# Reordered ScalarE and VectorE jobs, and attention scores in alternating pieces of 128 columns

**Trace summary.** How to read it: one execution, slowest core, us unless ns; L and a number is a source line. 1 busy time by engine, 2 the same in 40 slices (tenths; PEclk the granted TensorE clock), 3 DMA queues, 4 the chain that set the end, 5 groups by cost and what they waited for, 6 DMA issues and landing times.

```text
span 2002.0 us, 28095 instructions
## 1 busy us (share of the span) xinstructions
PE 1888.2 (94%) x11846; PEld 1341.4 (67%) x11846; DVE 693.8 (35%) x1639; ACT 561.2 (28%) x1163; POOL 287.7 (14%) x240
## 2 busy tenths in 40 slices
PE   6999999999999998999999999999998999999997
PEld 5887777777777676788875666555555655556554
DVE  4331222543856658711151222213222222222222
ACT  5322232323444444432321221212112121211211
POOL 2433433433000003355200000000000000000000
PEclk9999999999999999999999999999999999999999
DMA  9452322324222213145469999999999999999994
GB/s 288 124 161 75 79 79 69 84 64 95 43 58 59 53 44 126 43 140 187 147 282 415 429 417 427 426 428 428 426 426 427 420 422 420 422 424 410 427 427 184
DMA packets 175661, 505.88 MB, mean 253 GB/s; under 512 B 52642, under 2 KB 135970, under 8 KB 148906
## 3 DMA queue, kind: packets, MB, share of 16 engines
q1 hardware_dynamic: 173226, 495.63, 64.7%
q0 software_dynamic: 2304, 8.39, 1.0%
HBM read 495.85 MB, written 16.53 MB: 256 GB/s over the span
## 4 chain that ended last, share of the span: by engine, by line
PE 91%; issue 3%; DVE 3%; ACT 2%; DMA 1%; POOL 0%; SPq 0%; POOLq 0%; ACTq 0%; DVEq 0%
PE banks L916 25%; PE banks L1310 19%; PE banks L1340 12%; PE banks L1070 9%; PE banks L1283 6%; PE banks L1311 3%; PE banks L1230 3%; PE banks L1022 2%; PE banks L1003 2%; PE banks L1050 2%; PE banks L1231 1%; PE banks L965 1%; PE banks L1150 1%; PE banks L1010 1%; PE banks L1324 0%
## 5 line engine op out<-in xcount | busy, mean ns | idle before, releaser
L916 PE MATMUL banks<-ht_rounded,ring_rounded 128*128 128x512 f32 x1056 | 361.2, 396 | 4.9 <-ACT at_region L1453 4.9
L916 PEld LDWEIGHTS banks<-ht_rounded,ring_rounded 128*128 128x128 f32 x1056 | 196.8, 189 | 58.9 <-issue 14.2
L1311 PE MATMUL banks<-at_region,ht_region 128*64 128x256 f32 x896 | 200.1, 382 | 0.0
L1310 PE MATMUL banks<-at_region,ht_region 128*64 128x256 f32 x864 | 192.9, 382 | 6.0 <-issue 6.0
L804 POOL TENSOR_TENSOR ring_rounded<-ring_region,ring_rounded 128x512 fp32r<-128x512 f32 x100 | 127.2, 1304 | 469.9 <-ACT ring_rounded L1392 469.9
L2126 DVE TENSOR_TENSOR ring_region<-ring_region,banks 64x256 f32<-64x256 f32 x64 | 27.1, 423 | 381.3 <-ACT ring_region L1644 381.2
L1310 PEld LDWEIGHTS banks<-at_region,ht_region 128*64 128x64 f32 x864 | 118.5, 138 | 58.6 <-issue 19.1
L804 POOL TENSOR_TENSOR ring_rounded<-ring_region,at_rounded 128x512 fp32r<-128x512 f32 (+1 forms) x100 | 126.6, 1298 | 203.9 <-ACT at_rounded L1392 203.9
L1644 ACT ACTIVATE ring_region<-banks 64x256 f32<-64x256 f32 x64 | 24.2, 378 | 457.1 <-PE banks L1311 457.1
L916 PE MATMUL banks<-ht_rounded,at_rounded 128*128 128x512 f32 x352 | 143.9, 409 | 5.6 <-ACT at_region L1453 4.9
L1310 PE MATMUL banks<-x_region,ht_region 128*64 128x256 f32 x608 | 136.2, 383 | 2.6 <-issue 2.6
(11 more groups left out here) (290 smaller groups left out, 3390.5 us busy)
## 6 DMA issues: line engine op xcount, KB each, us to landing
at_region<-in_w_gate SPq DMA_DIRECT2D x27, 2048.0 KB, 21.1
at_region<-in_w_up SPq DMA_DIRECT2D x27, 2048.0 KB, 19.9
at_region<-in_w_down SPq DMA_DIRECT2D x27, 2048.0 KB, 23.2
x_region<-in_w_gate SPq DMA_DIRECT2D x19, 2048.0 KB, 21.8
ring_region<-in_w_in SPq DMA_DIRECT2D x36, 1024.0 KB, 6.0
x_region<-in_w_up SPq DMA_DIRECT2D x18, 2048.0 KB, 18.9
x_region<-in_w_down SPq DMA_DIRECT2D x17, 2048.0 KB, 25.2
ring_region<-in_w_down SPq DMA_DIRECT2D x10, 2048.0 KB, 23.2
```

The costliest lines, as they stand in the source:

```text
L916: ins = mm(out, w[:, k, 0:width], h[:, k, :], start=k == 0 and i == 0, stop=k == KT - 1 and i == 2)
L1310: mm(PJ[0:CAP, 0:D_EXPERT], x, gate[j], start=j == 0, stop=j == KT - 1)
L1311: ins = mm(PJ[CAP:2 * CAP, 0:D_EXPERT], x, up[j], start=j == 0, stop=j == KT - 1)
```

**Old kernel.**

| | us |
|---|---|
| median of 3 runs | 2003.47 |
| lowest, highest | 2003.39, 2005.43 |
| span of the profiled execution | 2002.0 |
| TensorE busy (matmul) | 1888.2 (94%) |
| VectorE busy | 693.8 (35%) |
| ScalarE busy | 561.2 (28%) |
| GpSimd busy | 287.7 (14%) |

**Reference program.**

```python
h = rms_norm(x, ln1[l])
proj = h @ w_in[l]
(a_q, a_k, a_v, b_q, b_k, b_v, b_f, c_q, c_kc, c_vc, c_ks, c_vs, c_kw, c_vw, c_g) = jnp.split(proj, split_points, axis=-1)
...
def block(i):                                   # forgetting attention; blocks of 128 queries
    ...
    s = (jnp.einsum('bqhd,bkhd->bhqk', qb, k).astype(jnp.float32) * scale
         + cq[..., :, None] - c[..., None, :])
    p = masked_softmax(s, mask)
    return jnp.einsum('bhqk,bkhd->bqhd', p.astype(v.dtype), v)
...
mix = jnp.concatenate([o_a.reshape(B, S, -1), o_b.reshape(B, S, -1), o_c], axis=-1)
x = x + mix @ w_out[l]
h = rms_norm(x, ln2[l])
x = x + hier_moe(h, router_group_w[l], router_group_b[l], router_expert_w[l],
                 router_expert_b[l], w_gate[l], w_up[l], w_down[l])
return rms_norm(x, ln_f)
```

**Change tried.** On TensorE the scores of a step are issued in pieces of 128 key columns that alternate between the two heads; `scores(2)` comes after `fill(0, 0)`. On ScalarE the rounding of a finished tile's successor is put in a list and done later in the step, after `exps(n + 2)`, or after `after_fill(n, 1)` where the tile that it serves begins by then. On VectorE `row_max(n + 2)` comes first in a step, and where a tile of keys ends, `normalise(n + 1)` comes before its `take_out` and before `copy_pT(n)`.

```diff
+BEGINS = {tile: (n, half) for n in range(len(ALL)) for half in range(2) for tile, lo, hi, _ in FILL[n][half] if lo == 0}
...
-                for half in range(2):
-                    rows = slice(half * HD, (half + 1) * HD)
-                    cols = slice(qb * P, (qb + 1) * P)
-                    if kind == "cmp":
-                        for p2 in range(2):
+                cols = slice(qb * P, (qb + 1) * P)
+                W = (qb + 1) * P
+                if kind == "cmp":
+                    for p2 in range(2):
+                        for half in range(2):
+                            rows = slice(half * HD, (half + 1) * HD)
                             ins = mm(S[:, par, half, p2 * CMP_PAD:(p2 + 1) * CMP_PAD], q[p2][rows, cols],
                                      kcT[rows, u, :], start=True, stop=True)
-                    elif kind != "both":
-                        W = (qb + 1) * P
-                        ins = mm(S[:, par, half, 0:W], q[pr][rows, cols], keys[kind == "win"][rows, 0:W],
-                                 start=True, stop=True)
-                if kind == "both":
-                    W = (qb + 1) * P
-                    for win in range(2):
-                        for half in range(2):
-                            rows = slice(half * HD, (half + 1) * HD)
-                            ins = mm(S[:, par, half, win * W:(win + 1) * W], q[pr][rows, cols], keys[win][rows, 0:W],
-                                     start=True, stop=True)
+                else:
+                    parts = ((0, 0), (1, W)) if kind == "both" else ((int(kind == "win"), 0),)
+                    for which, at in parts:
+                        for a in range(0, W, P):
+                            for half in range(2):
+                                rows = slice(half * HD, (half + 1) * HD)
+                                ins = mm(S[:, par, half, at + a:at + a + P], q[pr][rows, cols],
+                                         keys[which][rows, a:a + P], start=True, stop=True)
                 ins.then_inc(scores_ready, 1)
...
-            for n in range(LOOK):
+            for n in range(LOOK - 1):
                 scores(n)
+            fill(0, 0)
+            scores(LOOK - 1)
             for n in range(ALL_STEPS):
-                fill(n, 0)
+                if n > 0:
+                    fill(n, 0)
                 fill_out(n)
...
+            finished = []
+
             def after_fill(n, half):
                 for tile, lo, hi, turns in filling(n, half):
                     if lo < hi == KT:
                         take_out(tile)
-                        round_after(tile)
+                        finished.append(tile)
                     if turns:
                         take_turned(tile)
+
+            def round_finished(before=None):
+
+                while finished and (before is None or BEGINS.get(finished[0] + 2, before) <= before):
+                    round_after(finished.pop(0))
...
                 copy_pT(n)
                 if n + 2 < ALL_STEPS:
                     exps(n + 2)
+                round_finished()
                 after_fill(n, 1)
+                round_finished(before=(n + 1, 0))
...
             for n in range(ALL_STEPS):
-                after_fill(n, 0)
+                ends_k = any(COLUMNS[tile][1] == "k" and lo < hi == KT for tile, lo, hi, _ in filling(n, 0))
+                if n + 2 < ALL_STEPS:
+                    row_max(n + 2)
                 add_part(n)
                 split_quarters(n, 0)
-                if n + 2 < ALL_STEPS:
-                    row_max(n + 2)
+                if ends_k:
+                    normalise(n + 1)
+                    after_fill(n, 0)
                 copy_pT(n)
-                if n + 1 < ALL_STEPS:
+                if not ends_k and n + 1 < ALL_STEPS:
                     normalise(n + 1)
                 after_fill(n, 1)
```

**Estimate beforehand.** TensorE was taken to bound the kernel, busy nearly all the time. Savings of 6 + 6.5 + 2.5 + 1 = 16 us, less about 1 us for new waits, gave 15 us: 1988.5 us, range 1982 to 1998 us.

**Outcome.** New time over old: 1.0021, so close to no change.

| | before | changed |
|---|---|---|
| median of 10 runs each | 2003.43 | 2008.32 |
| lowest, highest | 1999.37, 2005.43 | 2006.26, 2011.90 |
| span of the profiled execution | 2002.0 | 2004.6 |
| TensorE busy | 1888.2 | 1886.4 |
| VectorE busy | 693.8 | 678.0 |

The ratio is 1.0021, 95% interval [1.0014, 1.0029]: the changed kernel is slower, by 4.9 us by the medians and by 4.2 us by the ratio. The two profiled executions lie 2.6 us apart.

What follows compares the result with a forecast made beforehand.

Steps and rivals of the forecast that it cites:

- the last term of the sum: Waits on TensorE that appear anew: about 1 us, taken off 16 us to give 15 us.
- the way to a slower kernel: Score weight loads, up to 12 us more, and late rounding stalling a tile 8 us: about 2009 us; slower, chance 0.05.
- The copy of the turned values: Projections wait 9.8 us for this ScalarE copy; moving the rounding behind it in most places gives 6 us back.
- The transposes' wait for `normalise`: Transposes wait 7.6 us in four places for VectorE; its new job order gives 6.5 us back.
- The first fill ahead of the third scores: The third score product waits once for exponentials; a whole projected tile now hides it, 2.5 us back.
- The pieces of the scores: Score matmuls in 48 steps: halves overlap already, so pieces save about 0.04 us each, 1 to 2 us less.

**Why the prediction was wrong.**

The prediction was 1988.5 us, faster by 15 us; the changed kernel took 2008.32 us, 4.9 us more than before, with ratio 1.0021 [1.0014, 1.0029]. The main cause is one deferred job. Once a tile is projected, ScalarE rounds the weights of the tile after the next, and GpSimd makes their low part; TensorE can't start that tile without both. In the changed kernel, the rounding for the key tile of the first NSA group, which could have followed the copy at 461.89 us, came at 476.98 us, because its new place in ScalarE's order lies behind the copy of a whole tile that TensorE still had to project (48 matmuls, for which ScalarE waited 11.26 us). GpSimd's low part, 4.93 us, came after it, and TensorE stood still for 8.50 us. With that one rounding put back in the step before, the kernel took 1996.59 us, ratio 0.9965 [0.9953, 0.9976], and the stall was gone. With the deferral alone put into the kernel before, it took 2016.18 us and had the same stall of 8.50 us. With all of the change but the deferral it took 1994.04 us, ratio 0.9955 [0.9941, 0.997].

**The step that failed** was the last term of the sum, about 1 us for waits that appear anew. What stands against it is 8.5 us for one wait, 2.7 us for the slow clock behind it, 1.4 us for another wait for a low part near the start, and waits of 1.29 us in three NSA groups, below. The deferral was judged by what stands behind the rounding on ScalarE, the copy of the turned values, and not by what the rounding feeds: the low part and then the tile itself. The change's own guard, which lets a rounding wait only if its tile doesn't begin by the next half step, counts half steps; one of them holds a whole tile of about 11 us of matmuls. A late rounding that stalls the next tile for 8 us was named as part of the way to a slower kernel, so the mechanism was in sight; the slower side got a chance of 5 in 100. That way was priced at about 2009 us, and that this lies next to the measured 2008.32 us is luck. It added up to 12 us for weight loads, which did not come, and 8 us for the stall with little given back: on 2003.5 us these make up to 2023 us, not 2009.

**The copy of the turned values, predicted as 6 us back: wrong sign.** The total wait went from 9.8 us in eight places to 11.5 us in five. The prediction left one tile out in which the rounding stays ahead of the copy, with its wait of 2.9 us. There are two such tiles, each projected and turned within one step, with waits of 2.92 and 2.94 us before; only 3.9 us were left for the other six places, so 6 us could not come back. These six short waits of 0.23 to 0.86 us did go away, but at the first of them TensorE now waits 1.36 us for the low part of the next tile, as its rounding was deferred too. The wait of 2.92 us at the start grew to 4.38 us (2.70 us with every rounding at once), the one of 2.94 us to 3.24 us, and in three NSA groups a wait of 1.29 us appeared that the kernel before hadn't. There the values are complete and turned within one short step. Rounding at once had overlapped with the values product and the transposes; deferred, it stands right ahead of the copy. The changed kernel's ScalarE and TensorE:

```profile
516.69 0.60 ACT L1440 ACTIVATE at_region<-banks 128x512 f32<-128x512 f32 x1 [4.31 <-PE banks L919]
...
520.39 1.93 ACT L1396 ACTIVATE ring_rounded<-ring_region 128x2048 fp32r<-128x2048 f32 x1
522.19 0.61 ACT L1457 ACTIVATE at_region<-banks 128x512 f32<-128x512 f32 x1
...
522.86 0.50 PE L919 MATMUL banks<-ht_rounded,at_rounded 128*128 128x512 f32 x1 [1.29 <-ACT at_region L1457]
```

Before, the rounding ran right after the first of these copies and was long over:

```profile
511.81 0.60 ACT L1436 ACTIVATE at_region<-banks 128x512 f32<-128x512 f32 x1 [4.31 <-PE banks L916]
512.31 1.90 ACT L1392 ACTIVATE ring_rounded<-ring_region 128x2048 fp32r<-128x2048 f32 x1
...
516.12 0.64 ACT L1453 ACTIVATE at_region<-banks 128x512 f32<-128x512 f32 x1
```

The three places cost 2.75, 1.35 and 1.37 us, together 5.5 us; in the first of them the clock fell as well.

**The transposes' wait for `normalise`, predicted as 6.5 us back: right.** It fell from 7.6 to 0.9 us, 6.7 us. In the three steps without a fill the changed kernel gained 2.26, 2.27 and 2.28 us. With every rounding at once those steps gained only some 0.8 us each, as the copy of the transposed probabilities then became the last to end: the gain needed the deferral too, which the prediction didn't say.

**The first fill ahead of the third scores, predicted as 2.5 us: too small.** At the first transposes the changed kernel was 6.5 us ahead, 1.15 us of which it had already at the first scores (136.47 against 137.62 us), and no run shows what gave them. About 5.3 us are left, against the wait of 2.5 us; how they divide between that wait and the slow clock in both kernels there (0.83 from 140 to 160 us) wasn't separated by a run. The longer wait of 4.38 us takes 1.5 us of it back.

**The pieces of the scores, predicted as 1 to 2 us less: about nothing, rather the other way.** Sixteen pieces took 1.16 us against 1.13 us for four records of the full width. With the scores whole again in the changed kernel the time was 2006.77 us against 2008.32 us. The reading that the two heads overlap already was right. The trace of the kernel before has the four records of 512 columns in two pairs, one record for each head: those of a pair start 7 ns apart, and the second pair starts 0.53 us after the first. The Trainium skill says in "TensorE: Matmul & The Clock Gate" (Part 3: Packing small matmuls — row/col tiling) that several matmuls run at the same time in the array when each has its own tiles of it; the trace agrees, by these 7 ns.

**The clock was not in the sum.** In the stall the granted clock fell to 0.50, which is 1.2 GHz, and TensorE worked 5.7 us at that level after it, which cost 2.7 us. The same page of the Trainium skill gives in Part 1 a gated clock of 1.2 GHz beside the full 2.4 GHz. The trace agrees: its granted clock is 0.50 in the stall and 1.00 again from 490 us, and the matmuls start 0.43 and 0.23 us apart.

**What to carry to other kernels.**

When a job is moved later on an engine that works in order, look at both sides: what it no longer delays, and who needs its result, through every engine in between. Count the distance in microseconds of the busiest engine's work that lies between the old and the new place, not in steps or half steps, for one half step may hold a whole tile and another only its transposes. Then add to a stall on TensorE what it does to the granted clock; here that was 2.7 us on 8.5 us.

**What the runs showed of the hardware that was not expected.**

The clock fell at some short waits and not at others of the same length. In the changed kernel the wait of 1.29 us at 522.86 us was followed by a window with 0.76, and the same wait in the next group, at 610.54 us, by no loss. In the kernel before, a wait of 2.24 us at 665.36 us stood in a window with 0.66, and one of 2.23 us at 578.87 us in one with 1.00. The windows of the changed kernel and of the kernel before:

```profile
520.00:525.00 5.00, 3.71 (x30) 2.94 (x27) 2.83 (x16) 3.97 (x13) 0.00 (x0) 0.90 0.72 116
525.00:530.00 5.00, 5.00 (x31) 3.84 (x31) 3.74 (x13) 4.12 (x9) 0.00 (x0) 0.76 0.00 0
```

```profile
570.00:580.00 10.00, 7.76 (x48) 4.79 (x48) 7.35 (x19) 6.62 (x15) 0.00 (x0) 1.00 0.00 0
...
665.00:670.00 5.00, 4.64 (x16) 2.64 (x17) 4.93 (x13) 2.88 (x9) 0.00 (x0) 0.66 0.00 0
```

In the kernel before this made the difference from step 60 to 61: the changed kernel, which hadn't waited there, gained another 1.26 us in it. The same holds for one place in all kernels: the wait for the turned values of the tile that is projected and turned in step 25. The clock is that of the slice of 5 us of the profile behind the wait, and the loss is what the kernel lost on the kernel before from step 25 to 26.

| kernel | wait | granted clock | loss |
|---|---|---|---|
| before | 2.94 | 1.00 | |
| changed | 3.24 | 0.77 | 1.93 |
| the one late rounding put back | 3.24 | 0.55 | 2.81 |
| every rounding at once | 2.93 | 0.76 | 1.62 |
| the scores whole again | 3.24 | 0.55 | 2.93 |
| the deferral alone | 3.24 | 1.00 | 0.29 |

So short waits on TensorE have a price that varies: here 1.3 to 2.6 us on top of the wait where the clock fell, and nothing where it did not. Single profiled executions may differ by that much without any cause in the code.
